# Norm, routing, dispatch and experts as part of one program, with weights loaded into freed regions

**Trace summary.** How to read it: one execution, slowest core, us unless ns; L and a number is a source line. 1 busy time by engine, 2 the same in 40 slices (tenths; PEclk the granted TensorE clock), 3 DMA queues, 4 the chain that set the end, 5 groups by cost and what they waited for, 6 DMA issues and landing times. The chain is left out here.

```text
span 2299.2 us, 36431 instructions
## 1 busy us (share of the span) xinstructions
PE 2140.6 (93%) x15892; PEld 1844.2 (80%) x15892; DVE 1153.2 (50%) x1230; ACT 795.4 (35%) x929; POOL 282.0 (12%) x129
## 2 busy tenths in 40 slices
PE   6999999999999999999999999989884699999996
PEld 6999989999999998899999999989884344444442
DVE  6565655775556655656765565767653311111110
ACT  4443456544344443466443345460131000000000
POOL 4223020011112213120021120300000000000000
PEclk9999999999999999999999999998886899999998
DMA  6555443545555554434545555320125399999995
GB/s 228 178 194 169 147 141 124 194 166 183 184 184 187 193 186 159 150 126 153 186 176 184 183 191 177 108 92 1 38 74 206 129 427 426 426 426 426 426 426 211
DMA packets 61373, 470.52 MB, mean 205 GB/s; under 512 B 11184, under 2 KB 12208, under 8 KB 12976
## 3 DMA queue, kind: packets, MB, share of 16 engines
q1 hardware_dynamic: 61232, 468.43, 54.7%
HBM read 467.36 MB, written 1.05 MB: 204 GB/s over the span
## 5 line engine op out<-in xcount | busy, mean ns | idle before, releaser
L1175 DVE TENSOR_TENSOR weights_low<-weights_raw,weights_high 128x2048 fp32r<-128x2048 f32 x246 | 575.1, 2340 | 328.4 <-ACT weights_high L1027 327.8
L1027 ACT ACTIVATE weights_high<-weights_raw 128x2048 fp32r<-128x2048 f32 x246 | 470.3, 1914 | 742.7 <-PE psum L815 462.9
L815 PE MATMUL psum<-inputs_a_high,weights_high 128*128 128x256 f32 x1744 | 502.5, 288 | 22.5 <-DVE weights_low L1175 20.8
L815 PE MATMUL psum<-inputs_a_low,weights_high 128*128 128x256 f32 x1744 | 495.2, 284 | 0.0
L815 PE MATMUL psum<-inputs_a_high,weights_low 128*128 128x256 f32 x1744 | 494.9, 284 | 0.0
L815 PEld LDWEIGHTS psum<-inputs_a_high,weights_high 128*128 128x128 f32 x1744 | 336.4, 193 | 29.8 <-DVE weights_low L1175 21.6
L815 PEld LDWEIGHTS psum<-inputs_a_low,weights_high 128*128 128x128 f32 x1744 | 336.4, 193 | 0.5
L815 PEld LDWEIGHTS psum<-inputs_a_high,weights_low 128*128 128x128 f32 x1744 | 336.3, 193 | 0.0
L815 PE MATMUL psum<-inputs_b_high,weights_high 128*128 128x256 f32 x896 | 257.2, 287 | 2.4 <-DVE inputs_b_low L1179 2.2
L815 PE MATMUL psum<-inputs_b_low,weights_high 128*128 128x256 f32 x896 | 255.5, 285 | 0.0
L815 PE MATMUL psum<-inputs_b_high,weights_low 128*128 128x256 f32 x896 | 255.3, 285 | 0.0
(11 more groups left out here) (481 smaller groups left out, 2960.9 us busy)
## 6 DMA issues: line engine op xcount, KB each, us to landing
weights_raw<-in_stream_dram SPq DMA_DIRECT2D x245, 1024.0 KB, 5.0
weight_ring<-in_experts_dram SPq DMA_DIRECT2D x64, 2048.0 KB, 17.2
weight_ring<-in_experts_dram SPq DMA_DIRECT2D x64, 1024.0 KB, 17.5
rel_bias<-in_bias_dram SPq DMA_DIRECT2D x1, 2304.0 KB, 10.1
memory_turned<-in_memT_dram SPq DMA_DIRECT2D x2, 1024.0 KB, 7.9
residual_turned<-in_xT_dram SPq DMA_DIRECT2D x1, 1024.0 KB, 7.0
out_dram<-residual SPq DMA_DIRECT2D x1, 1024.0 KB, 4.1
gate_a_blocks<-in_wa_dram SPq DMA_DIRECT2D x4, 128.0 KB, 5.3
```

Source lines behind the costliest of these rows:

```text
L815: last = nc.tensor.matmul(ps[:, bank, f * SEQ:(f + 1) * SEQ], x, y, start=(k == 0 and n == 0 and f == 0), stop=(k == kt - 1 and n == 2), s ...
L1027: nc.scalar.activation(t.high[:, q % NBUF, :], t.raw[:, q % NBUF, :], ACT.Copy).then_inc(m["high_done"], 1)
L1175: V.tensor_tensor(t.low[:, q % NBUF, :], t.raw[:, q % NBUF, :], t.high[:, q % NBUF, :].bitcast(F32), ALU.subtract).then_inc(m["split_done" ...
```

**Timings so far.**

| | before |
|---|---|
| median of 3 runs | 2298.55 us (2298.24 to 2299.36) |
| the profiled execution, its time | 2301.36 us |
| its span | 2299.2 us |
| TensorE busy / VectorE / ScalarE | 93% / 50% / 35% |
| DMA, GB/s in the last nine slices of 57.5 us...  | 129 427 426 426 426 426 426 426 211 |
| TensorE busy and granted clock, 1740 to 1760 us | 3.28 of 20.00 us, 0.51 |
| the same, 1760 to 1780 us | 8.06 of 20.00 us, 0.59 |
| the same, 1780 to 1800 us | 5.40 of 20.00 us, 0.54 |
| the same, 1900 to 2280 us | 371.09 of 380.00 us, 1.00 |
| gate/up matmuls waiting for weights by DMA | 8.1 us in 10 waits |
| issue of the output's store | 2294.29 us |

**Reference program.**

```python
grp_prob = softmax(hf @ w_group_router + b_group_router)
grp_p, grp_idx = top_k(grp_prob, 1)
exp_logits = (hf @ w_expert_router + b_expert_router).reshape(T, 4, 8)
sel_logits = take_along_axis(exp_logits, grp_idx[:, :, None], axis=1)[:, 0]
top_p, top_i = top_k(softmax(sel_logits), 2)
gates = grp_p * top_p / sum(top_p)
expert_id = grp_idx * 8 + top_i
# each token's row goes through its two experts, weighted by gates, summed:
hid = silu(xb @ w_expert_gate[e]) * (xb @ w_expert_up[e])      # 1024 -> 512
y_e = hid @ w_expert_down[e]                                   # 512 -> 1024
```

**Modification.** Norm, routing, dispatch and the experts become further steps of the first program, with no barrier between. The loads of the expert weights are issued from the point where regions of the first program are free: seven units of gate/up (2 MB each) and six of down (1 MB each). The router's products are taken from the rows before the norm, with the gain folded into the router's table, and scaled afterwards. Selections are made for one pair at a time, two pairs ahead, by one comparison; the gated selection is made and transposed inside the pair. The expert steps of all engines are written out 16 times in place of loops. The final adds and stores go by quarters. The overflow branch stays behind a barrier, with the store of its own results inside the branch. The bias table's load moves from step 2 to step 6. Many semaphores are shared, which changes names and counts alone and is left out below.

```diff
@@ expert_block, program
-            norm_phase(nc, c, c.x, gain, c.hT, a["experts"], scaled=c.xn, load=load)
-            routing_phase(nc, c, a)
-            dispatch_phase(nc, c, a)
-            sparse_experts_phase(nc, c, a["experts"], gain)
-
-        experts_phase(nc, c, a["experts"], c.rest)
...
-        expert_block(nc, c, a)
-        store_phase(nc, c, out)
@@ sync_program
-        if s == 2:
-            sp.dma_start(t.bias[:], a["bias"]).then_inc(m["bias_here"], 16)
-        if s == 8:
+        if s == 6:
             sp.wait_ge(m["spread_read"], 9)
-            for dst, name in ((t.masks, "masks"), (t.head_ones, "head_ones"), (t.ident2, "ident2"), (t.lora, "lora"), (t.gup, "gup")):
+            for dst, name in ((t.bias, "bias"), (t.masks, "masks"), (t.head_ones, "head_ones"), (t.ident2, "ident2"), (t.lora, "lora"), (t.gup, "gup")):
@@ new functions
+def third_sync(nc, sp, c, m, a):
+    t = c.t
+    def gate_up(g):
+        p, s = g // 4, STEP_ORDER[g % 4]
+        if g >= GU_UNITS:
+            sp.wait_ge(m["gu_used"], (g - GU_UNITS) // 2 + 1)
+        sp.dma_start(t.gu[g % GU_UNITS][:], a["experts"][p * 4 + s][:, 0:DOWN]).then_inc(m[f"gu_loaded_{g % GU_UNITS}"], 16)
+    def down(g):
+        p, s = g // 4, STEP_ORDER[g % 4]
+        if g >= DOWN_UNITS:
+            sp.wait_ge(m["down_used"], (g - DOWN_UNITS) // 2 + 1)
+        sp.dma_start(t.dn[g % DOWN_UNITS][:], a["experts"][p * 4 + s][:, DOWN:]).then_inc(m[f"down_loaded_{g % DOWN_UNITS}"], 16)
+    sp.wait_ge(m["rwkv_split"], 1)
+    gate_up(0)
+    gate_up(1)
+    gate_up(2)
+    sp.wait_ge(m["chunk_used"], FIRST + OUT2)
+    for dst, name in ((t.router, "router"), (t.router_bias, "router_bias"), (t.ordinals, "ordinals"), (t.slots1, "slots1"), (t.before, "before"), (t.ones3, "ones")):
+        sp.dma_start(dst[:], a[name]).then_inc(m["tables_here"], 16)
+    sp.wait_ge(m["merged_split"], 12)
+    gate_up(3)
+    down(0)
+    down(1)
+    gate_up(4)
+    sp.wait_ge(m["split_done"], TOTAL)
+    gate_up(5)
+    down(2)
+    sp.wait_ge(m["chunk_used"], TOTAL)
+    gate_up(6)
+    down(3)
+    down(4)
+    down(5)
+    for p in range(PAIRS):
+        for g in range(4 * p + GU_UNITS, min(4 * p + GU_UNITS + 4, 4 * PAIRS)):
+            gate_up(g)
+        for g in range(4 * p + DOWN_UNITS, min(4 * p + DOWN_UNITS + 4, 4 * PAIRS)):
+            down(g)
+    for n in range(4):
+        sp.wait_ge(m["added"], n + 1)
+        half, at = n // 2, slice(n % 2 * 512, (n % 2 + 1) * 512)
+        sp.dma_start(a["out"].rearrange("(t p) d -> p t d", p=P)[:, half, at], c.x[:, half, at]).then_inc(m["stored"], 16)
+    sp.wait_ge(m["stored"], 64)
+def third_tensor(nc, pe, c, m):
+    t = c.t
+    ps = c.ps
+    psf = c.psflat
+    mm = nc.tensor.matmul
+    pe.wait_ge(m["tables_here"], 144)
+    pe.wait_ge(m["router_gained"], 1)
+    for k in range(KT):
+        pe.wait_ge(m["x_ready"], 24 + k // 2 + 1)
+        for h in range(TT):
+            last = nc.tensor.transpose(ps[:, 4 + 2 * h + k // 4, k % 4 * P:(k % 4 + 1) * P], c.xT[:, k, h * P:(h + 1) * P], c.ident[:])
+        if k % 4 == 3:
+            last.then_inc(m["x_turned"], 1)
+        for h in range(TT):
+            mm(ps[:, 0, h * 64:h * 64 + N_GRP + N_EXP], c.xT[:, k, h * P:(h + 1) * P], t.router[:, k, :], start=(k == 0 and h == 0), stop=(k == KT - 1), skip_group_check=True)
+        if k % 2:
+            pe.wait_ge(m["squares_done"], KT + k // 2 + 1)
+            for h in range(TT):
+                for f in range(2):
+                    at = f * SEQ + h * P
+                    last = mm(ps[:, 0, 128 + h * 2:130 + h * 2], t.sqx[:, k // 2, at:at + P], t.ones3[:, 0:2], start=False, stop=(k == KT - 1 and f == 1), skip_group_check=True)
+    last.then_inc(m["sums_ready"], 1)
+    pe.wait_ge(m["assigned_ready"], 1)
+    mm(ps[:, 1, 0:N_EXP], t.before[:], t.assigned[:, 0, :], start=True, stop=True)
+    mm(ps[:, 1, N_EXP:2 * N_EXP], t.ones3[:], t.assigned[:, 0, :], start=True, stop=False)
+    mm(ps[:, 1, N_EXP:2 * N_EXP], t.before[:], t.assigned[:, 1, :], start=False, stop=True)
+    mm(ps[:, 1, 2 * N_EXP:3 * N_EXP], t.ones3[:], t.assigned[:, 0, :], start=True, stop=False)
+    mm(ps[:, 1, 2 * N_EXP:3 * N_EXP], t.ones3[:], t.assigned[:, 1, :], start=False, stop=True).then_inc(m["places_ready"], 1)
+    pe.wait_ge(m["zeroed"], 3)
+    pe.wait_ge(m["rows_copied"], 4)
+    for b in range(4):
+        mm(ps[:, 4 + b, :], c.ident[:], t.y[:, 0:512], start=True, stop=False)
+    def gather(p):
+        pe.wait_ge(m["selected"], p + 1)
+        if p == 0:
+            pe.wait_ge(m["rows_normed"], 2)
+        for k in range(KT):
+            for h in range(TT):
+                at = 1024 + k * PAIR
+                last = mm(psf[:, at:at + PAIR], t.xn[:, h, k * P:(k + 1) * P], t.sel[:, p % 2, h, :], start=(h == 0), stop=(h == 1))
+        last.then_inc(m["gathered"], 1)
...
+    def turn_hidden(p, half):
+        pe.wait_ge(m["hid_done"], 44 + p * 2 + half + 1)
+        for f in range(2):
+            last = nc.tensor.transpose(ps[:, half, f * P:(f + 1) * P], t.ehid[:, half, f * P:(f + 1) * P], c.ident[:])
+        last.then_inc(m["hidden_turned"], 1)
+        if half == 0:
+            pe.wait_ge(m["gated_selected"], p + 1)
+            for h in range(TT):
+                last = nc.tensor.transpose(ps[:, 0, 256 + h * P:256 + (h + 1) * P], t.gsel[:, h, :], c.ident[:])
+            last.then_inc(m["back_turned"], 1)
+    def scatter(p, final=False):
+        pe.wait_ge(m["back_ready"], p + 1)
+        for h in range(TT):
+            for n in range(2):
+                last = mm(ps[:, 4 + 2 * h + n, :], t.back[:, h * P:(h + 1) * P], t.y[:, n * 512:(n + 1) * 512], start=False, stop=final)
+                if final:
+                    last.then_inc(m["scattered"], 1)
+        if not final:
+            last.then_inc(m["scattered"], 1)
+    def outputs_copied(p):
+        pe.wait_ge(m["y_low"], p + 1)
+        pe.wait_ge(m["y_high"], p + 1)
...
+    gather(0)
+    pe.wait_ge(m["gathered_taken"], 1)
+    for p in range(PAIRS):
+        if p:
+            pe.wait_ge(m["back_ready"], p)
+        gate_up(p, 0)
+        if p < PAIRS - 1:
+            if p:
+                outputs_copied(p - 1)
+            gather(p + 1)
+        gate_up(p, 1)
+        turn_hidden(p, 0)
+        if p:
+            if p == PAIRS - 1:
+                outputs_copied(p - 1)
+            scatter(p - 1)
+        turn_hidden(p, 1)
+        if p < PAIRS - 1:
+            pe.wait_ge(m["gathered_taken"], p + 2)
+        down(p, 0)
+        down(p, 1)
+    outputs_copied(PAIRS - 1)
+    scatter(PAIRS - 1, final=True)
+def third_scalar(nc, act, c, m):
+    t = c.t
+    ps = c.ps
+    A = nc.scalar.activation
+    for b in range(4):
+        act.wait_ge(m["x_ready"], 24 + b + 1)
+        A(t.sqx[:, b, :], c.xT[:, 2 * b:2 * b + 2, :].rearrange("p f q -> p (f q)"), ACT.Square).then_inc(m["squares_done"], 1)
+    act.wait_ge(m["mean_ready"], 12)
+    A(t.stat3[:, 1, :], t.stat3[:, 0, :], ACT.Sqrt).then_inc(m["root_ready"], 1)
+    for n in (1, 3):
+        act.wait_ge(m["x_turned"], 2)
+        A(c.x[:, n // 2, n % 2 * 512:(n % 2 + 1) * 512], ps[:, 4 + n, :], ACT.Copy).then_inc(m["rows_copied"], 1)
+    act.wait_ge(m["rows_copied"], 4)
+    for h in range(TT):
+        A(t.xn[:, h, :], c.x[:, h, :], ACT.Identity, scale=t.stat3[:, 2, h:h + 1]).then_inc(m["rows_normed"], 1)
+    act.wait_ge(m["logits_shifted"], 1)
+    A(t.g4[:, 1], t.g4[:, 1], ACT.Exp).then_inc(m["logits_exp"], 1)
+    act.wait_ge(m["logits_shifted"], 2)
+    A(t.e8[:, 1], t.e8[:, 1], ACT.Exp).then_inc(m["logits_exp"], 1)
+    for p in range(PAIRS):
+        for half in range(2):
+            act.wait_ge(m["gu_used"], p * 2 + half + 1)
+            A(t.esilu[:, half, :], ps[:, half, 0:F_STEP], ACT.Silu).then_inc(m["silu_done"], 1)
+        act.wait_ge(m["hidden_turned"], p * 2 + 1)
+        act.wait_ge(m["back_turned"], p + 1)
+        A(t.ehidT[:, 0:2, :], ps[:, 0, 0:2 * P].rearrange("p (f s) -> p f s", f=2), ACT.Copy).then_inc(m["hidden_copied_0"], 1)
+        if p:
+            act.wait_ge(m["scattered"], p)
+        A(t.back[:], ps[:, 0, 256:512], ACT.Copy).then_inc(m["back_ready"], 1)
+        act.wait_ge(m["down_used"], p * 2 + 2)
+        A(t.y[:, 512:], ps[:, 3, :], ACT.Copy).then_inc(m["y_high"], 1)
+def third_vector(nc, dve, c, m, do):
+    BIG = 64.0
+    t = c.t
+    ps = c.ps
+    psf = c.psflat
+    V = nc.vector
+    tt = V.tensor_tensor
...
+    S = lambda i: t.stat3[:, i, :]
+    dve.wait_ge(m["sums_ready"], 9)
+    do(V.tensor_scalar(S(0), ps[:, 0, 128:132].rearrange("p (t two) -> p t two", two=2)[:, :, 0], 1.0 / D, EPS, ALU.mult, ALU.add), m["mean_ready"])
+    dve.wait_ge(m["x_turned"], 2)
+    V.tensor_copy(c.x[:, 0, 0:512], ps[:, 4, :]).then_inc(m["rows_copied"], 1)
+    dve.wait_ge(m["root_ready"], 13)
+    inverse_root(nc, do, S(2), S(0), S(1), S(3))
+    V.tensor_copy(c.x[:, 1, 0:512], ps[:, 6, :]).then_inc(m["rows_copied"], 1)
+    for h in range(TT):
```

(233 more changed lines are left out.)

620 lines of the change are left out of this document (183 added, 437 removed).

**Predicted.** Before the experts no engine was taken as the limit, but 78 us of small chained steps; in the pairs, TensorE work and weight DMA were about equally dear. Gains of 43 + 8 + 3 = 54 us gave 2244 us, range 2230 to 2264.

**Outcome.** Faster: a run takes 2.4% less time than it did.

| | before | after |
|---|---|---|
| median | 2298.95 us (2298.24 to 2300.10, 4 runs) | 2243.64 us (2242.98 to 2244.51, 4 runs) |
| the profiled execution, its time | 2301.36 us | 2243.74 us |
| its span | 2299.2 us | 2242.0 us |
| last residual add ends | 1736.7 us | 1735.4 us |
| first gate/up matmul starts | 1814.8 us | 1769.6 us |

The ratio is 0.9759, 95% interval 0.9746 to 0.9771: 55.3 us faster. Between the two profiled executions it is 57.2 us, as the one of before was 2.4 us above its median. These 57.2 us split so: 1.3 us ahead of the last residual add, 43.9 us between it and the first gate/up matmul (78.1 to 34.2), 8.4 us in the pairs (468.9 to 460.5), 3.6 us behind the last scatter (15.5 to 11.9).

What follows compares the result with a forecast made beforehand.

Steps and rivals of the forecast that it cites:

- 43 us less ahead of the experts: From last residual add to first gate/up matmul: one chain replaces the 78 us, so gate/up starts near 1771, 43 us earlier.
- small dependent steps and not an engine set the time before the experts: Between last residual add and first gate/up: 78 us of small chained steps, barriers, selections and a copy; no engine the limit.
- Transposes, router products and sums in 7 us: First stretch of the new chain after the last residual add: all short operations, estimated at 7 us.
- mean, root, row copies and logits: Next in the chain: mean, root and inverse 3 us, row copies and logits 2 us.
- Routing up to the assignments: Chain after the logits: 7 us, plus 1.5 us for ScalarE's table loads.
- From the assignments to the place counts: Chain after routing: place counts at 4 us, the idle time before their reading in the kernel before.
- The zeroing at 5.4 us, hiding the first selection: Chain ahead of the gather: zeroing matmuls take 5.4 us and hide the first small selection.
- The pairs in 461 us: Expert pairs: 469 us falls to 461 with more weights loaded ahead, two more transposes per pair included; gain 8 us.
- That waiting was 11 us of the 469 before: Expert pairs before: 469 us against about 458 from 16 periods of 28.69; the difference is waiting for weights.
- all of the weights loaded ahead lie in place when the experts start: Weight prefetch: 20 MB in place by 1771, a lead of over 30 us, so TensorE should not wait.
- The tail 3 us shorter: After the last scatter: the 15.5 us tail loses perhaps 3 us to the quartered adds and stores.
- The rival: Unrolled expert code starves TensorE of instructions: 4 us per pair costs 64 us, about 2308; chance of slower 0.04.

**Why the prediction was right, and which terms were off.**

The prediction was 2244 us, from 43 us less ahead of the experts, 8 less in the pairs and 3 less at the end; measured was 2243.64 us. The main cause of the 55.3 us is the chain of small dependent steps ahead of the experts. Between the last residual add and the first gate/up matmul it went from 78.1 to 34.2 us; TensorE had been busy for only 26.8 of the 78.1.

The two largest pieces of these 43.9 us were tried in the kernel before. Making the selections pair by pair alone made it 19.9 us faster, moving 120 of the 147 semaphore clears into the expert block 7.0 us, and both together 26.5 us. In the trace with both, the chain took 50.3 us, so 27.7 of the 43.9 us are theirs. The other 16.1 us were read from traces and not tried alone:

- 10.4 us between the last add and the logits (24.1 us in the trace with both, 13.7 in the changed kernel). The rows are no longer turned and copied ahead of the norm, the transposes and the router's products run together on the rows as they are, and two block boundaries are gone.
- 1.4 us between the logits and the place numbers (11.7 to 10.2), with one boundary less.
- 3.4 us between reading the place numbers and the zeroing (3.3 us to none): a boundary, small table operations, and a 0.9 us write of zeros that GpSimd now makes beside the path.
- 1.0 us in the zeroing itself (6.4 to 5.45 us), at a granted clock of 0.57 there and 0.65 in the changed kernel.

A boundary between small blocks is a minor part of each: four more of them cost 4.6 us.

Point by point:

- That small dependent steps and not an engine set the time before the experts: right. From the last add to the first gate/up it took 34.2 us, and the terms of the prediction add to 34.9. That the sum came so close is in part luck: one term was 4.3 us too small, and three others together 5.0 us too large.
- Transposes, router products and sums in 7 us: wrong, 11.3 us. This was the mis-sized term. Of their four equal rounds the first two took 2.1 us each at a granted clock of 1.00 (2.4 GHz), the last two 3.7 and 4.1 us at 0.52 and 0.50 (1.2 GHz). So 3.6 us went to the clock alone, which fell behind 4 us of such transposes and small products in which TensorE had no gap. The same cost showed in the kernel before with the clears moved: 1.65 us of the 8.8 won were given back, as the router's products ran at 0.50 throughout.
- What made up for it: mean, root, row copies and logits took 2.8 us where 5 had been set, as the copies ran beside the root and the table for it had been loaded during the transposes. Routing up to the assignments took 7.3 us, not 8.5, with 1.36 us of waiting for the exponentials behind the scaling of the rows on ScalarE. From the assignments to the place counts it took 2.4 us, not 4; there lies no block boundary now.
- The zeroing at 5.4 us, hiding the first selection: right, 5.45 us.
- The pairs in 461 us, as a deeper prefetch ends the waits for weights: right, 460.5 us. With the changed kernel's ring of weight buffers cut back from 21.0 MB (the prediction said 20) to the 12.6 MB of before, it took 2254.43 us, 10.8 us more, with 8.2 us listed as waits for weights. So depth is the cause, and not the replacement of the loops by written-out code.
- That waiting was 11 us of the 469 before: about right, and more than the 8.1 us that the profile lists. The stretch became 8.4 us shorter though two more transposes per pair added 3.5, so some 11.9 us of waiting went; the cut back ring, traced once, brought 11.6 back. The list leaves out what a wait does to the clock: behind the longest one, 2.7 us, the last gate/up group of before ran its first 2.8 us at a granted clock of 0.50 and lasted 8.43 us in place of 7.09. And a pair of before that waits takes 29.5 us in place of 28.7, with 0.6 us listed. The working of that term was loose: 16 periods of 28.69 us are 459.0, and the first scatter isn't missing from the stretch, as the last one is made behind the pairs. Only the last gather is, 3.8 us, and starting and ending waits make up for part of it.
- That all of the weights loaded ahead lie in place when the experts start: true (the stream pauses at about 1757 us, gate/up starts at 1769.6), but hardly needed. With all the first loads put off by 31 us the kernel took 2245.35 us, 1.7 us more.
- The tail 3 us shorter: right, 3.6 us. Each quarter of the result is added and stored while the next one is still being made. It wasn't tried alone. The span still lasts 11.9 us beyond the last scatter.
- The rival, TensorE starved by instruction fetches in the written-out code: it had no such waits in the pairs, and was busy 459.4 of 460.6 us. The queue that brings instructions moved 2.08 MB in the whole span, against 1.87 MB before.

In the seven slices from 1794 to 2186 us the weight stream of the changed kernel moved 424 to 426 GB/s. The page "Perfetto Trace Analysis" of the Trainium skill (section "Roofline", in its note on over 100% of HBM) states that a single active core is bounded by its 16 DMA engines at about 435 GB/s. The trace agrees: the stream stays a little below that.

At 425 GB/s a pair's 12.6 MB take 29.6 us, against 28.9 us of TensorE work. With the shallow ring a pair did take 29.5 us once the lead was used up. The stream is the slower of the two by 0.6 to 0.7 us per pair, and the deeper lead pays for that until the last pair.

**What to carry to other kernels.**

Where a weight stream is a few per cent slower than the compute that eats it, give it a deep ring: 21.0 MB of lead in place of 12.6 was worth 10.8 us here, and asking for it 31 us sooner only 1.7. Between two heavy stages, read the timeline for what is prepared for all of the next stage at once; preparing it a step or two ahead, inside the steps, gave 19.9 us. A block boundary is cheap at 1 us, but count the semaphores that it clears: 120 of them cost 7 us. Where a chain of small TensorE steps is priced, read the granted clock there: 3.6 us of the 4.3 that the prediction missed in its first step were the clock.
